# A decoder layer on one core: the sample's last steps placed elsewhere, and constant products ahead of TensorE's waits

**Profiler page.** The page is one execution under the profiler, slowest core; times in us unless marked ns, Lnnn a source line. Parts: engine busy times, 40 slices in busy tenths (PEclk is TensorE's granted clock), DMA queues, the critical chain, the costliest instruction groups (busy, mean ns, idle before and its releaser), DMA issues.

```text
span 806.5 us, 11828 instructions
## 1 busy us (share of the span) xinstructions
PE 729.1 (90%) x4406; PEld 586.0 (73%) x4406; DVE 522.9 (65%) x845; ACT 334.5 (41%) x730; POOL 294.0 (36%) x195
## 2 busy tenths in 40 slices
PE   3699999999979999999898998797697699899996
PEld 2599998888858887888666775665565566678884
DVE  6756675355367688776678859978657784772122
ACT  7523332313202231231358467576287555551101
POOL 2344456566645456656134217104115520000000
PEclk9799999999989999999789588999595799999999
DMA  7753787967589679868613412002103302612221
GB/s 235 259 156 104 214 240 234 294 225 280 154 288 358 201 279 338 313 209 271 216 54 108 77 53 79 1 1 78 53 1 130 105 1 79 2 56 104 105 104 53
DMA packets 80243, 123.31 MB, mean 153 GB/s; under 512 B 13751, under 2 KB 57063, under 8 KB 80186
## 3 DMA queue, kind: packets, MB, share of 16 engines
q0 software_dynamic: 18432, 67.12, 24.9%
q1 hardware_dynamic: 61754, 55.43, 23.3%
HBM read 109.79 MB, written 12.77 MB: 152 GB/s over the span
## 4 chain that ended last, share of the span: by engine, by line
PE 72%; DVE 13%; ACT 5%; issue 5%; DMA 4%; SPq 0%; ACTq 0%; DVEq 0%
PE ps L1767 11%; PE ps L1769 10%; PE ps L1768 10%; PE ps L1828 7%; PE ps L1812 4%; PE ps L1900 4%; PE ps L1901 4%; PE ps L1902 4%; PE ps L1742 4%; PE ps L1795 3%; PE ps L1797 2%; PE ps L1796 2%; DMA qrep_c<-q_d 2%; PE ps L1845 2%; ACT E L1002 1%
## 5 line engine op out<-in xcount | busy, mean ns | idle before, releaser
L1767 PE MATMUL ps<-xh,wh 128*128 128x344 f32 x576 | 195.2, 339 | 1.5 <-DVE xl L1183 1.5
L1768 PE MATMUL ps<-xl,wh 128*128 128x344 f32 x576 | 185.3, 322 | 0.0
L1769 PE MATMUL ps<-xh,wl 128*128 128x344 f32 x576 | 185.2, 322 | 0.0
L1767 PEld LDWEIGHTS ps<-xh,wh 128*128 128x128 f32 x576 | 109.5, 190 | 23.0 <-issue 22.2
L1768 PEld LDWEIGHTS ps<-xl,wh 128*128 128x128 f32 x576 | 109.8, 191 | 0.0
L1769 PEld LDWEIGHTS ps<-xh,wl 128*128 128x128 f32 x576 | 109.3, 190 | 0.0
L728 POOL DMA_INDIRECT kbuf<-in_cache_a_k,index x64 | 79.3, 1239 | 72.7 <-DVE sc L1242 56.2
L736 POOL DMA_INDIRECT vbuf<-in_cache_a_v,index x64 | 66.8, 1044 | 98.7 <-PE ps L1742 83.4
L1240 DVE TENSOR_TENSOR prod<-kbuf,qrep 128x1024 f32<-128x1024 f32 x64 | 84.5, 1320 | 25.1 <-DMA kbuf<-in_cache_a_k,index 15.4
L721 POOL TENSOR_TENSOR wl<-wraw,wh 128x1024 fp32r<-128x1024 f32 x24 | 65.4, 2724 | 82.7 <-ACT wh L846 81.8
L1002 ACT ACTIVATE E<-T,negmax 128x128 f32<-128x128 f32 (+7 forms) x96 | 73.6, 768 | 28.2 <-DVE negmax L1381 28.1
(11 more groups left out here) (259 smaller groups left out, 1243.2 us busy)
## 6 DMA issues: line engine op xcount, KB each, us to landing
wraw<-in_w_in SPq DMA_DIRECT2D x24, 512.0 KB
gate_d<-passing SPq DMA_DIRECT2D x8, 516.0 KB, 5.2
TMP<-gate_d SPq DMA_DIRECT2D x8, 516.0 KB, 3.6
xraw<-in_x_prompt SPq DMA_DIRECT2D x8, 512.0 KB, 4.5
out<-nat SPq DMA_DIRECT2D x8, 512.0 KB
kc<-in_w_out SPq DMA_DIRECT2D x8, 512.0 KB, 3.3
x_res<-in_x_prompt SPq DMA_DIRECT2D x8, 512.0 KB, 3.8
out<-y_sb SPq DMA_DIRECT2D x8, 512.0 KB, 2.8
```

The costliest lines, as they stand in the source:

```text
L1767: pe.matmul(pr, wh[t % 2][:, k, :], xh[:, k, cols], start=(k == 0), stop=False)
L1768: pe.matmul(pr, wh[t % 2][:, k, :], xl[:, k, cols], start=False, stop=False)
L1769: ins = pe.matmul(pr, wl[t % 2][:, k, :], xh[:, k, cols], start=False, stop=(k == KT - 1))
```

**Timings so far.**

| | before |
|---|---|
| median of 3 runs | 807.81 us (804.24 to 811.29) |
| the profiled execution: its time, its span | 808.34 us, 806.5 us |
| PE busy | 729.1 us (90%) |
| DVE busy | 522.9 us (65%) |
| ACT busy | 334.5 us (41%) |
| POOL busy | 294.0 us (36%) |
| granted clock of PE, mean | 0.924 |

**Computes.**

```python
qa, ka, va, ga, xb, gb, qc, kc, vc, gc = project(x, ln_pre, w_in)      # rms_norm(x) @ w_in
a_core = diff_attn(qa, ka, va, lam)        # sample: over 4096 cached positions and the new one
xcv, _ = causal_conv(xb, state_conv, conv_w, conv_b)
r_gate = sigmoid(block_diag(xcv, w_r) + b_r); i_gate = sigmoid(block_diag(xcv, w_i) + b_i)
log_a = -8.0 * r_gate * softplus(-lru_lambda)
h = scan(exp(log_a), sqrt(-expm1(2 * log_a)) * (i_gate * xcv), h0)     # sample: one step
c_core = dilated(qc, kc, vc)               # sample: over 2048 cached positions and the new one
y = concat([rms_norm(a_core) * (1 - lam_init) * silu(ga), h * silu(gb), c_core * silu(gc)]) @ w_out
out = x + rms_norm(y, ln_post)
```

**Modification.** The sample's recurrence goes to the projection: DVE's `sample_lru` and its partners on ACT stand at steps 131 to 168, and the gate products become a job (sgate) at step 142 in bank JB. The rest of `sample_last` is cut by round: a tail at 27, A over rounds 30 to 34, the products and the root of A's norm at 35 and 36, C over rounds 38 to 42, the splits at 43 and 44. PE gets `keep_busy`: products of two constants into a bank that is written anew afterwards, 8 each in rounds -1 and 0, and before the wait for pd_done a number by q (22 a head of A, 18 a head of C).

```diff
+JOBS.append((142, "sgate", 0, 0))
+S_CONV, S_PRE, S_TANH, S_LOG, S_EXP, S_SQ, S_ROOT, S_H = (131, 133, 134, 137), 145, 148, 151, 154, 157, 161, (166, 168)
-SAMPLE_AT = 34
+S_TAIL, S_NEW, S_A, S_MS, S_RMS, S_GA, S_C, S_MIXH, S_MIXL = 27, 28, range(30, 35), 35, 36, 37, range(38, 43), 43, 44
+BUSY_A, BUSY_C = (5, 5, 5, 4, 2, 1, 0, 0), (4, 4, 4, 3, 2, 1, 0, 0)
...
 ACT, projection
+                if step == S_TANH:
+                    act.wait_ge(s_lru, 1)
+                    act.activation(w1[:, 2:4, :], w1[:, 2:4, :], ACT.Tanh, scale=0.5).then_inc(s_lru_act, 1)
+                if step == S_EXP:
+                    act.wait_ge(s_lru, 2)
...
 DVE, projection
+            def sample_lru(step):
+                if step in S_CONV:
+                    j = S_CONV.index(step) - 1
...
+                    if j < 0:
+                        dve.wait_ge(evac, 3 * (TI["xb3"] + 1))
+                        dve.wait_ge(job_out, JOB_NO["state", 0, 0] + 1)
+                        link(dve.tensor_tensor(y, sx, par(3), ALU.mult))
+                        link(dve.tensor_tensor(y, y, par(4), ALU.add))
+                    else:
+                        link(dve.tensor_tensor(z, st[:, :, :, j], par(j), ALU.mult))
+                        link(dve.tensor_tensor(y, y, z, ALU.add))
...
                 if step < PSTEPS:
                     sample_events(step)
+                sample_lru(step)
...
 DVE, attention
-            def sample_last(i):
+            def sample_last(u):
-                if i == 9:
...
+                if u in S_A:
+                    i = S_A.index(u)
...
+                    if i < 2:
+                        for r in range(2):
+                            hd, rw = 2 * i + r, slice(64 * r, 64 * r + 64)
+                            dve.tensor_copy(num[rw, i], res_a[rw, :, 8 * i + 2 * hd:8 * i + 2 * hd + 2])
...
-                if i == 13:
...
+                if u in S_C:
+                    i = S_C.index(u)
...
-                sample_last(u - SAMPLE_AT)
+                sample_last(u)
...
 PE
+                elif k == "sgate":
+                    pe.wait_ge(s_conv, 1)
+                    for g in range(2):
+                        for f in range(4):
+                            ins = pe.matmul(ps[:, JB, 32 * g + 8 * f:32 * g + 8 * f + 8], bdiag[:, f, g, :],
+                                            w1[:, 1, 8 * f:8 * f + 8], start=True, stop=True)
...
+            def keep_busy(n, bank):
+                for _ in range(n):
+                    pe.matmul(ps[:, bank, 0:P], ident[:], ones[:], start=True, stop=True)
...
             def turn(u):
                 h, q = UNITS[u]
-                pe.wait_ge(pd_done, u + 1)
...
                     i = GROUP_NO[u, g]
                     if i >= 2:
                         pe.wait_ge(pt_out, i - 1)
+                    if g == 0:
+                        keep_busy((BUSY_A if h < HA else BUSY_C)[q], 4 + i % 2)
+                        pe.wait_ge(pd_done, u + 1)
...
                 if u + 1 < NU:
                     scores(u + 1)
+                if u <= 0:
+                    keep_busy(8, JB)
...
-                if u - SAMPLE_AT == 1:
+                if u == S_MS:
                     pe.wait_ge(acc_out, NB)
-                    pe.wait_ge(s_conv, 1)
-                    for g in range(2):
-                        for f in range(4):
-                            ins = pe.matmul(ps[:, VB, 64 + 32 * g + 8 * f:72 + 32 * g + 8 * f], bdiag[:, f, g, :],
-                                            w1[:, 1, 8 * f:8 * f + 8], start=True, stop=True)
-                    ins.then_inc(s_pe, 1)
-                if u - SAMPLE_AT == 10:
-                    pe.wait_ge(s_dve, 9)
+                    pe.wait_ge(s_dve, 6)
                     pe.matmul(ps[:, VB, 64:80], bones[:], w1[:, 8, 0:16], start=True, stop=True).then_inc(s_pe, 1)
```

More of the change, by code:

```diff
@@ L102 @@
     JOBS.append((_s + 13, "cpv", _b, 0))
+JOBS.append((142, "sgate", 0, 0))
+S_CONV, S_PRE, S_TANH, S_LOG, S_EXP, S_SQ, S_ROOT, S_H = (131, 133, 134, 137), 145, 148, 151, 154, 157, 161, (166, 168)
+assert S_CONV[0] > KT * (TI["xb3"] + 1) and S_H[1] > KT * (TI["gb3"] + 1)
 SPLIT_AT = [(NT - 7) * KT + 3, (NT - 6) * KT + 3, (NT - 3) * KT + 3, (NT - 3) * KT + 6]
@@ L117 @@
 MIX_C_AT = 52
-SAMPLE_AT = 34
+S_TAIL, S_NEW, S_A, S_MS, S_RMS, S_GA, S_C, S_MIXH, S_MIXL = 27, 28, range(30, 35), 35, 36, 37, range(38, 43), 43, 44
 WO_AT = {41 + k: k for k in range(KT)}
 YS_AT = {51 + i + i // 4: i for i in range(8)}
-assert PSTEPS + 2 * SAMPLE_AT > max(PICK_AT) and SAMPLE_AT + 15 < min(YS_AT)
+assert PSTEPS + 2 * S_TAIL > max(PICK_AT) and S_MIXL < min(YS_AT)
 ITEMS = []
@@ L397, in build @@
         s_dve, s_act, s_pe = sem("s_dve"), sem("s_act"), sem("s_pe")
+        s_lru, s_lru_act = sem("s_lru"), sem("s_lru_act")
         mh_done, ml_done = sem("mh_done"), sem("ml_done")
@@ L920, in job_evac @@
                     turn_no[0] += 1
+                elif k == "sgate":
+                    ins = act.activation(w1[:, 2:4, :], ps[:, JB, 0:64].rearrange("p (g n) -> p g n", n=32), ACT.Copy)
                 elif k == "cpv":
@@ L989, in _ @@
                     job_evac(ji)
+                if step == S_TANH:
[3 more added lines that the diff above has]
+                    act.wait_ge(s_lru, 2)
+                    act.activation(w1[:, 4, :], w1[:, 2, :], ACT.Exp)
+                    act.activation(w1[:, 5, :], w1[:, 2, :], ACT.Tanh, scale=-1.0).then_inc(s_lru_act, 1)
+                if step == S_ROOT:
+                    act.wait_ge(s_lru, 3)
+                    act.activation(w1[:, 5, :], w1[:, 5, :], ACT.Sqrt).then_inc(s_lru_act, 1)
             def exps(u):
@@ L1057, in root_steps @@
                        .then_inc(item_read, 1)
-            def sample_last(i):
-                if i == 1:
+            def sample_last(u):
+                if u == S_NEW:
                     act.wait_ge(s_dve, 5)
@@ L1064, in sample_last @@
                     act.activation(ds_a[:], m_a[:], ACT.Exp, scale=SCALE_A).then_inc(s_act, 1)
[L1065 to L1076, removed]
+                if u == S_RMS:
+                    act.wait_ge(s_pe, 1)
                     act.activation(w1[:, 9, 0:16], ps[:, VB, 64:80], ACT.Sqrt, bias=eps[:, 0:1]).then_inc(s_act, 1)
-                if i == 14:
+                if u == S_MIXH:
                     act.wait_ge(smix, 1)
@@ L1324, in sample_events, with par @@
                        .then_inc(dsc_done, 1)
+            r3 = lambda i, n, m: w1[:, i, 0:n * m].rearrange("p (a b) -> p a b", b=m)
+            sx = us[:, TI["xb0"]:TI["xb0"] + 4, :]
+            st = sT[:, :, 0:24].rearrange("p f (b k) -> p f b k", k=3)
+            h0 = sT[:, :, 24:32]
+            mix = w1[:, 6:8, :].rearrange("p a (k b) -> p (a k) b", b=NB)
+            oa = r3(3, 2, NB)
+            def par(i):
+                return pT[:, :, i:i + 1].to_broadcast([P, 4, NB])
+            def sample_lru(step):
+                if step in S_CONV:
+                    j = S_CONV.index(step) - 1
+                    y, z = r3(1, 4, NB), r3(8, 4, NB)
+                    if j < 0:
[6 more added lines that the diff above has]
+                        link(dve.tensor_tensor(y, y, z, ALU.add))
+                    if j == 2:
+                        dve.nop().then_inc(s_conv, 1)
+                if step == S_PRE:
+                    dve.wait_ge(job_out, JOB_NO["sgate", 0, 0] + 1)
+                    for g in range(2):
+                        link(dve.tensor_tensor(r3(2 + g, 4, NB), r3(2 + g, 4, NB), par(5 + g), ALU.add))
+                    dve.nop().then_inc(s_lru, 1)
+                if step == S_LOG:
+                    dve.wait_ge(s_lru_act, 1)
+                    link(dve.tensor_scalar(w1[:, 2:4, :], w1[:, 2:4, :], 1.0, None, ALU.add))
+                    link(dve.tensor_tensor(r3(2, 4, NB), r3(2, 4, NB), c4[:].unsqueeze(2).to_broadcast([P, 4, NB]), ALU.mult))
+                    dve.nop().then_inc(s_lru, 1)
+                    link(dve.scalar_tensor_tensor(out=w1[:, 3, :], in0=w1[:, 3, :], scalar=0.5, in1=w1[:, 1, :],
+                                                  op0=ALU.mult, op1=ALU.mult))
+                if step == S_SQ:
+                    dve.wait_ge(s_lru_act, 2)
+                    link(dve.tensor_tensor(w1[:, 9, :], w1[:, 4, :], w1[:, 4, :], ALU.mult))
+                    dve.scalar_tensor_tensor(out=w1[:, 5, :], in0=w1[:, 9, :], scalar=1.0, in1=w1[:, 5, :],
+                                             op0=ALU.add, op1=ALU.mult).then_inc(s_lru, 1)
+                if step == S_H[0]:
+                    dve.wait_ge(s_lru_act, 3)
+                    link(dve.tensor_tensor(w1[:, 3, :], w1[:, 3, :], w1[:, 5, :], ALU.mult))
+                    link(dve.tensor_tensor(r3(4, 4, NB), r3(4, 4, NB), h0, ALU.mult))
+                if step == S_H[1]:
+                    link(dve.tensor_tensor(w1[:, 11, :], w1[:, 3, :], w1[:, 4, :], ALU.add))
```

(67 more changed lines are left out.)

**Predicted.** Attention was taken as PE-bound wherever DVE delivers in time, with losses to idle time behind the sample's DVE blocks and to half clock. Gains of 32 us less 6 of costs, 26 us, gave 782 us, range 766 to 802.

**After the run.** The edit cost 1.2% of the run time.

| | before | after |
|---|---|---|
| median | 807.8 us (804.24 to 811.29, 10 runs) | 818.41 us (812.72 to 820.6, 10 runs) |
| ratio to before | | 1.0119 (95%: 1.0091 to 1.0147) |
| profiled execution: time, span | 808.34, 806.5 us | 818.07, 816.3 us |
| PE busy | 729.1 us | 752.9 us |
| granted clock of PE, mean | 0.924 | 0.958 |

What follows compares the result with a forecast made beforehand.

Steps and rivals of the forecast that it cites:

- strongest other side: DVE has already delivered, so all 42 us of products land on in-order PE's path: about 820 us; slower by over 1%: 0.05.
- 4 us for 176 constant products: Charge for products before waits in units with little work, where nearly all of their time was expected to be absorbed.
- 32 us of gains: Attention: idle time regained behind the sample's DVE blocks plus time regained from half-clock stretches, before 6 us of costs.
- 16 of them from PE's clock: Less time at half clock in attention: 8 us in 400 to 460 us and 8 in 560 to 620.
- 2 of new costs: The sample's pieces on DVE and ACT and the new waits in the projection cost 2 us.
- The 0.24 us for one product: Price per constant product, from eight like-shaped attend products of a last unit taking 1.89 us in the chain.
- 42 us forecast as their whole price: All 176 constant products at 0.24 us each, before any absorption in waits.
- 8 us for the clock in 400 to 460 us: Granted mean 0.76 there; worth 14 us if PE alone set the pace, cut to 8 because DVE is busy.
- 8 more in 560 to 620: Time at half clock in 560 to 620 us should fall with the sample's blocks, giving 8 us.
- a cap from DVE's busy time: In 400 to 460 us DVE is busy 49.81 of 60 us, so the clock gain was taken as 8, not 14.
- 16 us of idle time behind the sample's blocks on DVE: PE idle time regained: 8 us in 560 to 580, 4 in 635 to 640, 4 in 600 to 620.
- 8 us credited for the long wait in 560 to 580 us: PE, busy only 11.69 of 20 us there behind the sample's DVE work, should regain 8 us of idle time.

**Why the prediction was wrong.**

The prediction said 782 us and the kernel takes 818.4, 1.2% slower than before. It named the mechanism that came true, constant products on PE's path and a time of about 820 us, as its strongest other side, and gave a kernel slower by over 1% a chance of 0.05. Two of its steps failed. It charged 4 us for 176 constant products where they cost 19.2, and it counted 32 us of gains, 16 of them from PE's clock, less 2 of new costs, where the change without the products gained 9.3 (at a mean clock of 0.926, next to the 0.924 of before). The first makes 15 of the 36 us between forecast and measurement and turns a gain into a loss; the second makes 21.

**The main cause: the 176 constant products stand on PE's path.** With the products taken out, and all else of the change kept (below: the moves alone), the kernel took 799.17 us against 818.41: they cost 19.2 us. Put alone into the kernel before, they took it from 808.48 to 831.55 us: 23.1 us. The step that failed here is the sentence that nearly all would be absorbed in waits, with a charge of 4 us. 160 of the products stand ahead of the transposes in 48 of the 64 units, but PE had hardly ever waited for DVE's probabilities there. In the kernel before, in 395 to 720 us, its transposes (line 1812) waited for them eight times in all 64 units: 16.2 us in five waits, and

```profile
PE ps L1812 <- DVE E L1394: 1.8, 3, 1.1
```

Three of the eight waits, 7.5 us, lie in units of 7 or 8 blocks, which got no products. That leaves five in the 48 units, 10.5 us, and most of that is one wait (its length in brackets):

```profile
571.40 0.90 PE L1812 MATMUL ps<-ident,E 128*128 128x128 f32 x3 [8.11 <-DVE E L1397]
```

A wait that is written in the program is no idle time. PE first makes the scores of a later unit and the attend products of an older one, and DVE is mostly done by then. One unit of the last head shows it, first without the products (start and length in us; PE, then DVE):

```profile
677.17 0.65 PE L1868 MATMUL ps<-PT,v_c 128*64 128x128 f32 x4
677.75 0.55 PE L1852 MATMUL ps<-ident,E 128*128 128x128 f32 x3
```
```profile
674.79 0.42 DVE L1459 TENSOR_SCALAR E<-E,rden 128x384 f32<-128x384 f32 x1
```

The three transposes (line 1852) of the unit's 384 columns follow straight on the attend products (1868); their probabilities (1459) had been ready since 675.21, 2.5 us before. The same unit with four products (line 1835; each leaves two records):

```profile
693.41 0.65 PE L1868 MATMUL ps<-PT,v_c 128*64 128x128 f32 x4
693.99 1.16 PE L1835 MATMUL ps<-ones,ident 128*128 128x128 f32 x8
694.99 0.49 PE L1852 MATMUL ps<-ident,E 128*128 128x128 f32 x3
```
```profile
690.10 0.42 DVE L1459 TENSOR_SCALAR E<-E,rden 128x384 f32<-128x384 f32 x1
```

The probabilities are ready at 690.52, the products begin at 693.99 and the transposes follow at 694.99: 1 us for four products, and everything behind it is 1 us later. ScalarE, which copies the transposes, says it from the other side. Its waits for them in 395 to 720 us (total us, times, longest), without the products and with them:

```profile
ACT PT L1032 <- PE ps L1852: 21.4, 39, 1.6
```
```profile
ACT PT L1032 <- PE ps L1852: 50.9, 55, 2.8
```

The 0.24 us for one product was right (0.25 us here). What was off is the share absorbed: of the 42 us forecast as their whole price, about half stayed on the path (19.2 or 23.1 us). Where the other half went can be estimated from the two traces, without and with the products. From the projection's last product to the first output product the length grew by 20.3 us (308.8 to 329.1), and the time in which PE is not busy fell by 6.8 (36.9 to 30.1). So of the 42 us only about 7 went into idle time of PE; the remaining 15 or so, an estimate, were made up by the higher clock, at which PE's other work took less time.

**The first 16 products stand behind the scores of the first two units, and part of them run at half clock.** The way from the projection to head 0 takes 5.97 us without products and 10.83 with them. On PE after:

```profile
392.48 3.56 PE L1835 MATMUL ps<-ones,ident 128*128 128x128 f32 x16
...
396.60 2.05 PE L1835 MATMUL ps<-ones,ident 128*128 128x128 f32 x16
```

DVE, which had nothing to read, waited behind them for a product that the second eight held up:

```profile
399.00 0.17 DVE L1278 COPY m_a<-ps 128x8 f32<-128x8 f32 x1 [5.35 <-PE ps L1737]
```

In the 4 us for all the products the prediction had no term for this place, which alone got 4.9 us longer.

**The higher clock gave little time back; it made room for part of the products.** The prediction took 8 us for the clock in 400 to 460 us and 8 more in 560 to 620. The clock did rise, from 0.926 without products to 0.958 with them, but where it rose the most DVE sets the pace. Two units in head 1, without products, then with them (in the columns of the table by stretch; the granted clock is the third number from the end):

```profile
444.12:449.30 5.18, 5.18 (x28) 3.31 (x27) 5.07 (x12) 2.23 (x7) 0.04 (x1) 0.54 0.36 114
...
454.66:462.84 8.18, 8.18 (x37) 6.13 (x37) 8.07 (x12) 3.17 (x7) 3.66 (x2) 0.50 0.44 106
```
```profile
450.51:455.71 5.20, 4.75 (x40) 3.61 (x39) 5.09 (x10) 3.18 (x10) 1.22 (x2) 1.00 0.44 148
...
461.08:469.56 8.48, 6.15 (x45) 4.96 (x39) 8.37 (x12) 4.46 (x10) 3.29 (x2) 0.90 0.42 100
```

At 0.54 of the clock the first unit takes 5.18 us, at 1.00 it takes 5.20: DVE is busy 5.07 and 5.09 us of it. All of head 1 takes 42.11 us at 0.68 and 42.43 at 0.84. Cut at the reciprocals of every unit, attention has 63 stretches. In 31 of them DVE is busy at least 95% of the time without the products. With the products PE's time at 1.2 GHz in these fell from about 53 to 19 us, and yet they got 3.1 us longer (138.0 to 141.1); the 32 others got 11.1 us longer (157.2 to 168.3). The prediction took a cap from DVE's busy time, but as a mean over 60 us (49.81); most of the units at half clock are ones that DVE fills. There the products cost little: heads 1, 2, 4 and 5 pay 2.5 us together for 80 products, while the way to head 0 and heads 3, 6 and 7 pay 15.2 us for 74, and head 0 pays 2.6 for 22. The clock's rise is likely part of why they are cheap there: in head 1 PE is busy 40.63 us without the 22 products and 39.65 with them. What they would cost at the old clock, no run shows. The Trainium skill, TensorE: Matmul & The Clock Gate, section "Why this matters for your kernels", advises against idle gaps between bursts of matmuls, since throughput drops behind them. The mean clock rose with the products (0.926 without, 0.958 with), which fits, though no run shows that it rose because gaps were filled; the time grew all the same. A high clock is worth something only where PE is the engine waited for.

**The moved steps gained 9.3 us, not 16 and their share of the clock.** The prediction took 16 us of idle time behind the sample's blocks on DVE, and part of the 16 us of clock. With the moves alone, heads 4 to 6, where the blocks were, fell from 118.09 to 105.52 us, 12.6 us. Heads 0 to 3 grew by 2.7 us, over half of it in head 3, where the tail and three of the five pieces of A now stand; that these pieces are the cause was not tested. The projection was 1.4 us longer, but that is no price of the recurrence in it: with the same steps in it, it took 389.41 us in the kernel after, less than the 389.82 of before. Of the 8 us credited for the long wait in 560 to 580 us, head 4 gave 4.5 (42.65 to 38.14), and the longest wait there is still 7.4 us (8.1 before): the last piece of A fell into the stretch of POOL's work in which the old block had stood. With the moves alone, DVE and then POOL:

```profile
565.27 2.38 DVE L1505 SCALAR_TENSOR_TENSOR w<-w,neglam 128x16 f32<-128x16 f32 x1
...
569.38 3.25 DVE L1470 SCALAR_TENSOR_TENSOR TMP<-xb,pT,TMP 128x1023 f32<-128x1023 f32 x1
```
```profile
565.27 2.35 POOL L787 TENSOR_TENSOR QL<-qc,QH 128x1024 fp32r<-128x1024 f32 x1
```

An operation on 16 columns that took 0.24 us at its old place takes 2.38 us and ends with POOL's, and a step of the convolution behind it (line 1470) takes 3.25 us where it took 1.28 in the kernel before. How much of the shortfall is due to this was not tested.

What held: the blocks of the sample's work on DVE did cost PE time, the moves do give it back, and the strongest other side named the right cause. That its 820 us lie near the measured 818.4 is luck. Its own terms, 42 us on the path less 26 gained, give 824 and not 820, and both are over twice too large: measured, 19.2 less 9.3.

**What to carry to other kernels.**

Filler work ahead of a wait is free only where the engine really idles, or where another engine sets the pace anyway: count in the trace how often it idles at that wait (here at 5 of 48 places, 10.5 us) before placing filler there. Before a higher clock is credited with time, ask unit by unit which engine sets the pace; half-clock stretches of PE often lie where another engine is full, and a mean over several units hides it. When a change has two halves, time each alone: here one gives 9.3 us and the other takes 19.2.

**What the runs showed of the hardware.**

- A tiny DVE operation can last as long as the POOL operation beside it: 2.38 us for 128x16 where the same took 0.24 us in the kernel before, ending at 567.65 us with POOL's 567.62. The Trainium skill, SBUF — State Buffer, section "Who interferes with whom", says that a DVE operation with two inputs in SBUF contends with a GpSimd one that reads SBUF, and that the later one blocks until the first ends. Both operations are of those kinds, and the ends agree.
- PE's clock can fall while PE is being fed. After 2.16 us idle behind the projection the granted clock was still 1.00 (2.4 GHz); then, under the first eight constant products, in 392 to 394 and 394 to 396 us after:

```profile
392.00:394.00 2.00, 2.00 (x14) 1.93 (x15) 0.92 (x6) 0.88 (x4) 0.00 (x0) 0.69 0.74 244
394.00:396.00 2.00, 2.00 (x12) 1.77 (x11) 0.00 (x0) 0.00 (x0) 0.00 (x0) 0.50 0.96 309
```

  Those eight took 3.56 us and the next eight, with the clock back, 2.05. With the moves alone, after the same idle time, the fall came later: 1.00 in 390 to 396 us, then 1.2 GHz in the first units of head 0:

```profile
397.14:401.13 3.99, 3.28 (x14) 2.75 (x15) 3.85 (x10) 2.00 (x8) 0.51 (x1) 0.50 0.89 323
```

  With the products the same unit (400.24 to 404.23 us) ran at 1.00 and took the same 3.99 us.
